# A feed-forward stage in three parts instead of two, with the last down projection by column tiles

**Trace summary.** How to read it: one execution, slowest core, us unless ns; L and a number is a source line. 1 busy time by engine, 2 the same in 40 slices (tenths; PEclk the granted TensorE clock), 3 DMA queues, 4 the chain that set the end, 5 groups by cost and what they waited for, 6 DMA issues and landing times.

```text
span 2628.9 us, 41418 instructions; the slowest of 8 cores (2611.0 to 2628.9 us)
## 1 busy us (share of the span) xinstructions
PE 2404.1 (91%) x15844; PEld 1496.8 (57%) x15844; DVE 1254.5 (48%) x1657; ACT 837.6 (32%) x1560; POOL 668.3 (25%) x780
## 2 busy tenths in 40 slices
PE   5899989999999999878699987999999999999992
PEld 3576555556655556544356654666656666665661
DVE  3687445555455555457733336444421144444115
ACT  3665445222222222145510002444410044443110
POOL 0000001654546545365311210111101111110330
PEclk9999999999999999999899998999999999999996
DMA  9553473443343433313244543444434544443446
GB/s 208 127 106 58 60 111 72 90 102 68 88 83 77 101 70 88 68 25 54 43 96 102 111 94 52 72 74 73 74 57 67 83 77 72 73 75 54 72 70 136
DMA packets 111778, 215.85 MB, mean 82 GB/s; under 512 B 26144, under 2 KB 56992, under 8 KB 111520
## 3 DMA queue, kind: packets, MB, share of 16 engines
q0 software_dynamic: 42192, 136.02, 32.1%
q1 hardware_dynamic: 69392, 77.18, 11.3%
HBM read 319.53 MB, written 33.04 MB: 134 GB/s over the span
## 4 chain that ended last, share of the span: by engine, by line
PE 82%; DVE 8%; issue 3%; ACT 2%; DMA 2%; POOL 0%; SPq 0%; DVEq 0%; ACTq 0%; POOLq 0%
PE pb L441 54%; PE pb L661 9%; PE pb L747 6%; PE pb L753 6%; DVE arena L1320 1%; PE pb L601 1%; DMA o_x<-work 1%; DVE arena L1383 1%; DVE arena L1352 1%; PE pb L598 1%; DVE arena L1299 1%; DVE work L1137 1%; PE pb L634 1%; PE pb L638 1%; PE pb L588 1%
## 5 line engine op out<-in xcount | busy, mean ns | idle before, releaser
L441 PE MATMUL pb<-arena,wsl 128*128 128x363 bf16 (+5 forms) x10080 | 1622.1, 323 | 98.3 <-ACT work L987 36.2
L441 PEld LDWEIGHTS pb<-arena,wsl 128*128 128x128 bf16 x10080 | 991.7, 99 | 705.3 <-issue 145.4
L1137 DVE SCALAR_TENSOR_TENSOR work<-work,prm_s 128x1120 f32<-128x1120 bf16 (+2 forms) x304 | 416.2, 1370 | 475.6 <-ACT work L1046 337.0
L661 PE MATMUL pb<-arena,work 128*128 128x342 bf16 (+1 forms) x1984 | 249.3, 284 | 5.5 <-DVE work L1249 5.5
L661 PEld LDWEIGHTS pb<-arena,work 128*128 128x128 bf16 x1984 | 163.1, 98 | 85.8 <-issue 11.9
L1035 ACT CAST work<-pb 128x364 bf16<-128x364 f32 (+1 forms) x172 | 79.7, 465 | 351.0 <-PE pb L441 311.9
L753 PE MATMUL pb<-arena,wsl 128*128 128x363 bf16 (+1 forms) x1008 | 174.2, 322 | 10.4 <-DVE arena L1368 10.4
L1401 POOL DMA_DIRECT2D wsl<-w_up x86 | 45.5, 529 | 533.6 <-PE pb L441 515.0
L747 PE MATMUL pb<-arena,wsl 128*128 128x363 bf16 (+1 forms) x1056 | 180.5, 320 | 0.4 <-DMA wsl<-w_down 0.3
L1375 DVE TENSOR_TENSOR arena<-arena,pb 128x363 f32<-128x363 f32 (+1 forms) x96 | 51.2, 533 | 271.5 <-PE pb L753 271.5
L747 PEld LDWEIGHTS pb<-arena,wsl 128*128 128x128 bf16 x1056 | 103.8, 99 | 62.4 <-issue 3.4
(11 more groups left out here) (204 smaller groups left out, 2257.3 us busy)
## 6 DMA issues: line engine op xcount, KB each, us to landing
wsl<-w_in POOLq DMA_DIRECT2D x92, 512.0 KB, 7.4
wsl<-w_up POOLq DMA_DIRECT2D x86, 512.0 KB, 5.6
wsl<-w_down POOLq DMA_DIRECT2D x48, 352.0 KB, 4.4
work<-st_ssm SPq DMA_DIRECT2D x64, 256.0 KB, 2.9
o_sssm<-work SPq DMA_DIRECT2D x64, 256.0 KB, 2.4
wsl<-w_out POOLq DMA_DIRECT2D x32, 512.0 KB, 7.4
arena<-xT SPq DMA_DIRECT2D x20, 448.0 KB, 6.4
arena<-xT SPq DMA_DIRECT2D x16, 545.0 KB, 4.7
```

What stands on the lines that cost most here:

```text
L441: x = pe.matmul(pb[bank][:, 0:n], lhsT=w[:, k, :], rhs=rhs(k), start=(first and k == 0), stop=(last and k == nk - 1))
L661: x = pe.matmul(out, lhsT=diag[:, i, :], rhs=rhs, start=(i == 0), stop=(i == 30))
L1137: x = dve.scalar_tensor_tensor(out=dst[:, 0:n], in0=src[:, i:i + n], scalar=w[:, i:i + 1], in1=dst[:, 0:n], op0=ALU.mult, op1=ALU.add)
```

**Timings so far.**

- median of 3 runs: 2632.2 us (2625.62, 2632.2 and 2672.32)
- profiled execution, its own time: 2629.96 us
- span of the slowest core in the profile: 2628.9 us (cores 2611.0 to 2628.9)
- TensorE busy, matmuls: 2404.1 us, 91%
- VectorE, ScalarE, GpSimd busy: 1254.5, 837.6, 668.3 us
- share of TensorE in the chain that ended last: 82%
- last matmul of the down projection ends: 2573.1 us (start 2571.35 and 1.71 of busy time)
- TensorE idle at the start of each of the two down projections: 5.21 us each, released by VectorE L1368
- GpSimd, adding a block of 128x1088 squares: 2482 ns
- stretch 2568 to 2629: VectorE busy, granted TensorE clock: 32.76 us of 61, 0.61

**Task.**

```python
def layer(x, ...):
    x = x + mixer(rmsnorm(x, norm_mix_w), ...)          # SSD group and convolution group, unchanged here
    h = rmsnorm(x, norm_ffn_w)
    u = h @ w_up                                        # D 2048 -> 2 * 5504
    u = causal_dwconv(u, state_ffn_conv, conv_w, conv_b)  # width 3, each channel by itself
    g, v = split(u, 2)
    x = x + (silu(g) * v) @ w_down                      # 5504 -> 2048
    return rmsnorm(x, norm_final_w)                     # y = x * rsqrt(mean(x * x) + 1e-5) * norm_final_w
```

**Change tried.** The 43 strips are cut into three parts of 22, 14 and 7. The first two down projections split their strips into equal halves (11 and 11, 7 and 7) and begin with the first halves of output blocks 0 and 1, then the second halves of both. The third part's strips go into the slots of `gv` from 14 on, and the space of slots 0 to 13 takes all of the third part's down weights (16 blocks of 7 strips), loaded during the first four strips of the third up projection by 16 transfers on GpSimd's queue, four behind each strip. The third down projection runs tile by tile (416, 416, 256 columns), all 16 output blocks of a tile ahead of the next; its first seven blocks leave out the last strip and come back for it.

For the first two tiles ScalarE squares and GpSimd sums each block, and TensorE's sum over partitions stands five blocks into the second tile and ten blocks into the third; for the last tile the squares are kept in bf16 and TensorE sums the 16 blocks itself. The root is `exp(-0.5 * ln(...))` on ScalarE in place of a square root and VectorE's reciprocal. VectorE scales the blocks of a finished tile between the additions of the next one, from its 9th block on in the second tile and from its 14th in the third. The stores follow the new tiles.

```diff
...
 FPRE = 1026 + 6 * NSEQ
 XLEN, FLEN = XPRE - 3, FPRE - 2
 KH = 22
-FHALF = ((0, KH), (KH, NKF))
+FPARTS = ((0, KH), (KH, 36), (36, NKF))
+GV0 = (0, 0, 14)
+LT = ((0, 416), (416, 416), (832, 256))
+NL = NKF - 36
 NSLOT = 4
 NH0 = 3
 ORDER = list(range(16, 24)) + list(range(16))
...
 for _o in range(NK):
     UNITS.append(("out", _o, 16, 16))
     UNITS.append(("out", _o, 0, 16))
-for _k0, _k1 in FHALF:
+for _p, (_k0, _k1) in enumerate(FPARTS):
     for _s in range(_k0, _k1):
         UNITS.append(("up", _s, 0, 16))
         UNITS.append(("up", NKF + _s, 0, 16))
-    for _o in range(NK):
-        UNITS.append(("down", _o, _k0, 11))
-        UNITS.append(("down", _o, _k0 + 11, _k1 - _k0 - 11))
+    if _p < 2:
+        for _o in range(NK):
+            UNITS.append(("down", _o, _k0, (_k1 - _k0) // 2))
+            UNITS.append(("down", _o, _k0 + (_k1 - _k0) // 2, (_k1 - _k0) // 2))
 UNIT = {u: i for i, u in enumerate(UNITS)}
 
 
...
     h2T = xcx
     x1 = arena[:, 0:2 * NK * NW].bitcast(F32).rearrange("p (k t) -> p k t", k=NK)
     gv = arena[:, b0:b0 + KH * NY].rearrange("p (k t) -> p k t", k=KH)
+    w_last = arena[:, b0:b0 + NK * NL * 128].rearrange("p (o k c) -> p o k c", o=NK, k=NL)
     xst = [arena[:, d0 + i * 2 * NK * XSW:d0 + (i + 1) * 2 * NK * XSW].bitcast(F32).rearrange("p (k t) -> p k t", k=NK) for i in range(NXS)]
     dtf = arena[:, d0 + NXS * 2 * NK * XSW:d0 + NXS * 2 * NK * XSW + 2 * (NP + NW)].bitcast(F32)
     assert d0 + NXS * 2 * NK * XSW + 2 * (NP + NW) <= b0
...
                             E.wait_ge(dve_wrote, ("h2", t))
                         take(BANK[("up", st, t)], act_wrote, ("up", st, t))
                         gemm(("up", st, t), n, w, lambda k: h2T[:, k, c0 - W0:c0 - W0 + n], NK, *([("w", UNIT[("up", st, 0, 16)])] if t == 2 else []))
-            nb = k1 - k0 - 11
+            if hf == 2:
+                break
+            nb = (k1 - k0) // 2
+            def down_half(o, half):
+                unit = ("down", o, k0 + half * nb, nb)
+                w = weights(unit)
+                for t, (c0, n) in enumerate(YT):
+                    a, b = c0 - HALO, BANK[("dn", hf, o, t)]
+                    if half == 0:
+                        take(b, dve_wrote, ("x2", hf, o, t))
+                    if o == 0 and t == 0:
+                        E.wait_ge(dve_wrote, ("gv", k0 + (half + 1) * nb - 1))
+                    for k in range(nb):
+                        x = pe.matmul(pb[b][:, 0:n], lhsT=w[:, k, :], rhs=gv[:, half * nb + k, a:a + n], start=(half == 0 and k == 0), stop=(half == 1 and k == nb - 1))
+                    x.then_inc(*mm_done.post(("dn" if half else "dna", hf, o, t), *([("w", UNIT[unit])] if t == 2 else [])))
+
+            down_half(0, 0)
+            down_half(1, 0)
+            down_half(0, 1)
+            down_half(1, 1)
+            for o in range(2, NK):
+                down_half(o, 0)
+                down_half(o, 1)
+        E.wait_ge(wlast_in, 0)
+
+        def down_last(o, t, k0, k1):
+            a, n = LT[t]
+            b = BANK[("dn", 2, o, t)]
+            if k0 == 0:
+                take(b, dve_wrote, ("x2", 2, o, t))
+            for k in range(k0, k1):
+                if o == 0 and t == 0:
+                    E.wait_ge(dve_wrote, ("gv", 36 + k))
+                x = pe.matmul(pb[b][:, 0:n], lhsT=w_last[:, o, k, :], rhs=gv[:, GV0[2] + k, a:a + n], start=(k == 0), stop=(k == NL - 1))
+            if k1 == NL:
+                x.then_inc(*mm_done.post(("dn", 2, o, t)))
+
+        def last_square(o):
+            n = LT[2][1]
+            if o == 0:
+                take(N3B[2], act_wrote, ("n3", 2))
+            E.wait_ge(act_wrote, ("sq5", o, 2))
+            x = pe.matmul(pb[N3B[2]][:, 0:n], lhsT=ones_b[:], rhs=sq6[:, o, :], start=(o == 0), stop=(o == NK - 1))
+            if o == NK - 1:
+                x.then_inc(*mm_done.post(("n3", 2)))
+
+        for o in range(7):
+            down_last(o, 0, 0, NL - 1)
+        for o in range(7):
+            down_last(o, 0, NL - 1, NL)
+        for o in range(7, NK):
+            down_last(o, 0, 0, NL)
+        for t in (1, 2):
             for o in range(NK):
-                ua, ub = ("down", o, k0, 11), ("down", o, k0 + 11, nb)
-                wa, wb = weights(ua), weights(ub)
-                for t, (c0, n) in enumerate(YT):
-                    a = c0 - HALO
-                    take(BANK[("dn", hf, o, t)], dve_wrote, ("x2", hf, o, t))
-                    if o == 0 and t == 0:
-                        E.wait_ge(dve_wrote, ("gv", k0 + 10))
-                    more = [("w", UNIT[ua])] if t == 2 else []
-                    b = BANK[("dn", hf, o, t)]
-                    for k in range(11):
-                        x = pe.matmul(pb[b][:, 0:n], lhsT=wa[:, k, :], rhs=gv[:, k, a:a + n], start=(k == 0), stop=False)
-                    x.then_inc(*mm_done.post(("dna", hf, o, t), *more))
-                    if o == 0 and t == 0:
-                        E.wait_ge(dve_wrote, ("gv", k1 - 1))
-                    more = [("w", UNIT[ub])] if t == 2 else []
-                    for k in range(nb):
-                        x = pe.matmul(pb[b][:, 0:n], lhsT=wb[:, k, :], rhs=gv[:, 11 + k, a:a + n], start=False, stop=(k == nb - 1))
-                    x.then_inc(*mm_done.post(("dn", hf, o, t), *more))
-        for t in range(3):
-            sums("n3", rstd2, pool_wrote, ("x2sum", NK - 1), t, (1, 3, 5)[t], YT, HALO)
+                down_last(o, t, 0, NL)
+                if o == (4 if t == 1 else 9):
+                    sums("n3", rstd2, pool_wrote, ("x2sum", NK - 1, t - 1), t - 1, N3B[t - 1], LT, 0)
+        for o in range(NK):
+            last_square(o)
 
 
     def act_program(E):
...
         root("n2", rstd2, WT, W0)
         stage_over(E, "act", 4, END4)
 
+        def root3(t):
+            c0, n = LT[t]
+            r = rstd2[:, c0:c0 + n]
+            E.wait_ge(mm_done, ("n3", t))
+            act.activation(out=r, in_=pb[N3B[t]][:, 0:n], func=AF.Ln, scale=1.0 / D, bias=epsb[:, 0:1]).then_inc(*act_wrote.post(("n3", t)))
+            E.wait_ge(act_wrote, ("n3", t))
+            act.activation(out=r, in_=r, func=AF.Exp, scale=-0.5).then_inc(*act_wrote.post(("r3", t)))
+
         n_ = 0
-        for hf, (k0, k1) in enumerate(FHALF):
+        for hf, (k0, k1) in enumerate(FPARTS):
             for s in range(k0, k1):
                 for w_ in range(2):
                     st, pi = w_ * NKF + s, n_ % 2
...
                         act.activation(out=sgl[:, 0:FLEN], in_=acc_f[0][:, 0:FLEN], func=AF.Silu).then_inc(*act_wrote.post(("sgl", s)))
                         E.wait_ge(act_wrote, ("sgl", s))
                     n_ += 1
+        for t, (c0, n) in enumerate(LT):
             for o in range(NK):
-                if hf == 0:
-                    continue
-                E.wait_ge(dve_wrote, ("x2", hf, o, 2))
-                if o > 0:
-                    E.wait_ge(pool_wrote, ("x2sum", o - 1))
-                act.activation(out=sq5[:, 0:NY], in_=x1[:, o, 2:NW], func=AF.Square).then_inc(*act_wrote.post(("sq5", o)))
-        root("n3", rstd2, YT, HALO)
+                E.wait_ge(dve_wrote, ("x2", 2, o, t))
+                m = t * NK + o
+                if t < 2:
+                    if m > 1:
+                        E.wait_ge(pool_wrote, ("x2sum", (m - 2) % NK, (m - 2) // NK))
+                    out = sq5[m % 2][:, 0:n]
+                else:
+                    out = sq6[:, o, :]
+                act.activation(out=out, in_=x1[:, o, 2 + c0:2 + c0 + n], func=AF.Square).then_inc(*act_wrote.post(("sq5", o, t)))
+                if t > 0 and o == (6 if t == 1 else 11):
+                    root3(t - 1)
+        root3(2)
 
 
     def dve_program(E):
...
             x.then_inc(*dve_wrote.post(("h2", t)))
         stage_over(E, "dve", 4, END4)
 
+        def down_add(hf, o, t):
+            c0, n = LT[t] if hf == 2 else YT[t]
+            a = 2 + c0 if hf == 2 else c0 - W0
+            E.wait_ge(mm_done, ("dn", hf, o, t))
+            if hf > 0:
+                E.wait_ge(dve_wrote, ("x2", hf - 1, o, t if hf == 1 else 2))
+            dve.tensor_tensor(out=x1[:, o, a:a + n], in0=x1[:, o, a:a + n], in1=pb[BANK[("dn", hf, o, t)]][:, 0:n], op=ALU.add).then_inc(*dve_wrote.post(("x2", hf, o, t)))
+
         n_ = 0
-        for hf, (k0, k1) in enumerate(FHALF):
+        for hf, (k0, k1) in enumerate(FPARTS):
             for s in range(k0, k1):
                 for w_ in range(2):
                     st, pi = w_ * NKF + s, n_ % 2
...
                 E.wait_ge(dve_wrote, ("cvf", n_ - 1))
                 if hf == 1 and s == k0:
                     E.wait_ge(mm_done, ("dn", 0, NK - 1, 2))
-                dve.tensor_tensor(out=gv[:, s - k0, 0:1024], in0=sgl[:, 0:1024], in1=acc_f[1][:, 0:1024], op=ALU.mult)
```

(88 more changed lines are left out.)

**After the run.** Faster: a run takes 1.4% less time than it did.

The changed kernel took 2590.49 and 2593.05 us against 2625.62 to 2632.2 us of the kernel before on the same chip; the ratio is 0.9859 (95% interval 0.9827 to 0.989), about 37 us or 1.4% faster. Two more executions of four, at 2803.95 and 2974.63 us, had four cores at a lower clock than the rest and are left out of all comparisons, as is one of the kernel before at 2672.32 us. The profiled execution took 2590.49 us, its slowest core 2589.5 us (cores 2574.5 to 2589.5).

What follows compares the result with a forecast made beforehand. The prediction took TensorE to bound the feed-forward stage and a tail without matmuls to set the end. Its terms: 2632 - 15 (strip wait) - 23 (tail) + 6 (given back) = 2600 us, range 2586 to 2614.

Steps and rivals of the forecast that it cites:

- The wait at the start of a down projection: Start of both old down projections: waiting for the last strip costs about 8 us each; the half-block order saves 15 us.
- The tail, 23 us to be saved: Behind the last down matmul: first tile's stores leave during matmuls, so 56 us shrink to 32 to 34, 23 saved.
- the store rate: In the tail: stores go at the DMA engines' rate, about 220 GB/s; scalings, last norm and 5.5 MB take about 26 us.
- the norm's latency: In the tail, ahead of the 26 us of remaining work and stores: brings the tail to 32 to 34 us.
- Given back, 6 us in the third down projection: GpSimd's lagging sums, the sum over partitions and the bank ScalarE's logarithm must free stop TensorE for about 6 us.
- The way to the other side: Up projection held up by 7.3 MB of resident weights for about 70 us: 2670 us; slower by over 2% 0.03.

**Why the prediction was right, and where its terms were not.**

The forecast was 2600 us, range 2586 to 2614, within 2%; the kernel took 2590.5 to 2593.1 us, ratio 0.9859 (0.9827 to 0.989). The size of the gain, about 37 us, was forecast as 32. Its causes, by runs that changed one thing: the order of halves that covers the wait for the last strip, put alone into the kernel before, gave 2614.5 us against 2629.3 (ratio 0.9944); the column tiles of 416, 416 and 256, alone, gave 2614.8 us against 2630.9 (ratio 0.994), because the output stores run faster; both together gave 2599.0 us against 2631.9 (ratio 0.9876, 0.9853 to 0.9898). That is the main part of the outcome, 33 us of 37. The third part with its resident weights and the norm between additions, which gives the change its shape, may account for the 4 us that are left (7 by the bare medians); the intervals of the two ratios overlap, so that isn't shown.

**The wait at the start of a down projection, 15 us to be saved: right.** Before, TensorE stood idle for 5.21 us in front of the second half of each down projection's first block, which needs the last strip, and then ran 22 matmuls in 6.2 us, at a granted clock of 0.50 and 0.58, where 3.4 is normal. After, the first down projection takes 162.8 us instead of 170.8, and the order of halves alone took 15 us off the kernel before. The covers were sized well: 10 us of matmuls left no wait, the second part's 6.3 us left 0.69 us, and with about 5.1 and 3.2 us of cover (33 and 21 matmuls, with the halves of each block in turn) 1.80 and 3.93 us of idle time came back.

**The tail, 23 us to be saved: the direction right, the size wrong.** It went from 55.8 us behind the last down matmul to 19.4, 36 us. The step that failed is the store rate: the prediction took the 220 GB/s of the old tail as the rate of the DMA engines and gave the last 5.5 MB 26 us; they took 17 us (2572.4 to 2589.5). That was the rate of those stores, not of the engines. The other 4 us or so lie in the norm's latency, for which the forecast had 6 to 8 us ahead of those stores: the first of them was issued 2.3 us behind the last down matmul, because the second tile's norm was over by then and the last norm ran beside its stores. With the new tiles each block's row of 1664 or 1024 bytes begins at byte 0, 1664 or 3328 of its 4352-byte row in the output; the stores move 355 to 377 GB/s at a full DMA share and land in 3.9 us (median). With tiles one column narrower, rows at byte 1660 and 3320, the landing rose to 13.9 us, the rate fell to 168 to 196 GB/s, and the kernel took about 11 us more (2602.5 us). The offset does this only under load: one core of that kernel moved rows at byte 1660 at 346 GB/s while few cores stored, and at 171 GB/s 6 us later. In the SBUF the blocks' rows lie 4360 bytes apart and begin 8 bytes in, by the kernel's own layout, so on that side the offsets change from block to block in every one of these kernels. In the kernel before, whose rows began at 1448 and 2900, the new widths alone brought the landing from 13.5 to 3.9 us on the slowest core and the tail from 56 to 44 us. The rest of the tail's shortening, 44 to 19 us, is work that moved under the matmuls: two of three norms, their square roots and VectorE's reciprocals (2.4 us a tile, now gone), and the scalings of the first tile. With all scalings put back behind the last addition the tail was 30.3 us; no run takes the rest apart.

The Trainium skill's page "DMA: Bandwidth & Descriptors", section "How a descriptor splits into AXI transactions", says that a descriptor that doesn't start on a 256-byte boundary begins with a transaction from the boundary below, and that the bytes before its start cost beats, of 32 bytes each, without being used. Taking a row as a descriptor, that makes 148 beats of a block's three rows with the narrower tiles and 140 with the new ones, 6% more (an estimate from that page). The traces don't agree: the narrower tiles' rate was about half. The new second tile, whose rows at byte 1664 aren't on such a boundary, was no slower: its stores of 832 KB landed in 4.1 us (median), the third tile's of 512 KB in 3.7. What the runs show is a border somewhere between multiples of 8 bytes (1448, 3320) and multiples of 128 (1664); they don't tell where it lies, nor whether it is a row's start or its end that counts.

**Given back, 6 us in the third down projection: the named waits right, two more not seen.** The wait for GpSimd's sum (0.95 us) and for the bank behind ScalarE's logarithm (4.32 us) are the 5 to 6 us that were forecast. Behind the second, TensorE's clock was granted 0.50 (1.2 GHz) for 3 us. What the forecast lacked is VectorE as a limit, in two pieces. While it alternated, an addition and a scaling of 416 columns took 1.45 us a block where TensorE's block takes 1.21. Then the eight scalings that were left over ran in a row ahead of the third tile's first addition: nine scalings, 6.43 us, between two additions, while TensorE filled the eight banks with the third tile's blocks. So TensorE waited another 2.77 and 1.29 us for additions; with all scalings put behind the last addition the first of these waits was gone and the second 0.67 us. No run moved the eight alone. In sum the third down projection takes 64.8 us where its matmuls at full clock need 51.8, an estimate from the first down projection (162.8 us for 352 weight blocks times 1088 columns; the third has 112 times 1088). Moving the first norm sum to a bank that is wanted later removed the 4.32 us, but the wait for additions grew to 3.92, with the clock at 0.50 to 0.57 for 7 us behind it; the projection became 2.5 us shorter and the kernel took 2586.2 us (ratio 0.9833, 0.9805 to 0.9862), an interval that overlaps with that of the change.

**The way to the other side, resident weights holding up the up projection: it did not happen.** TensorE was busy for 103.9 of the 103.9 us of that stage, at a DMA share of 0.61 on the whole. The forecast's 7.3 MB are twice too many: the trace has 16 transfers of 224 KB, 3.7 MB.

So the total came out close in part by luck, because two errors had opposite signs: 13 us too little for the tail, and 7 us too little given back.

**What to carry to other kernels.**

Before taking the rate of a busy DMA stretch as a limit, look at where the rows of its transfers begin and end in DRAM, and at how many stores are under way: a tile width that makes them fall on round byte offsets cost nothing here and was worth as much as covering two stalls of TensorE. Where a matmul stage waits for the last input of its sum, run the parts of the next outputs that need only the earlier inputs, and size that cover by the measured latency. When a norm is moved under the next tile's matmuls, add up the engine that does both jobs per block, leave no run of the second job ahead of the next tile's first block, and give its PSUM result a bank that isn't wanted soon.

**What the runs showed of the hardware that was not expected.**

At a DMA share of about 1, stores of rows of 1.0 to 1.7 KB ran at 317 to 377 GB/s with row offsets 0, 1664 and 3328, and at 168 to 227 GB/s with 1660 and 3320 or 1448 and 2900. It takes load as well: in the kernel with 415 columns the first tile's stores, few at a time, still landed in 4.5 to 6.2 us, and one core moved the second tile's rows, at byte 1660, at 346 GB/s and then, with most cores storing, at 171. The DMA share was 0.92 and 1.09 in these two stretches, so it doesn't tell them apart.

VectorE's scaling is slower beside GpSimd's additions. Timeline of VectorE and GpSimd after; the last two rows have no GpSimd work beside them.

```profile
2545.49 0.57 DVE L1424 TENSOR_TENSOR arena<-arena,pb 128x416 f32<-128x416 f32 x1
2545.71 1.06 POOL L1619 TENSOR_TENSOR work<-work 128x416 f32<-128x416 f32 x1 [0.59 <-ACT work L1120]
2545.98 1.24 DVE L1449 SCALAR_TENSOR_TENSOR arena<-arena,prm_s,work 128x416 f32<-128x416 f32 x1
...
2569.33 0.65 DVE L1449 SCALAR_TENSOR_TENSOR arena<-arena,prm_s,work 128x416 f32<-128x416 f32 x1 [0.22 <-ACT work L1077]
...
2569.90 0.41 DVE L1424 TENSOR_TENSOR arena<-arena,pb 128x256 f32<-128x256 f32 x1
```

It took 0.81 to 1.26 us beside GpSimd and 0.65 alone. At 0.65 us an addition and a scaling would take about 1.1 us a block, less than TensorE's 1.21: an estimate from these rows (0.49 us from the addition's start to the scaling's, 0.57 from a scaling's start to the next addition's). The Trainium skill's "GPSIMD Engine Reference", section "1. Specifications", says that the two contend when VectorE's instruction has two SBUF inputs; the scaling reads `x1` and the root from the SBUF, and the trace agrees.
